# Moving the score products behind the projection, and the state's low part to GpSimd, in a retention phase

## The diff under test

It changes the VALUE tiles in four places. The two score products are issued after the whole projection, not inside it. ScalarE splits the next x and weights at the tile's start, and rounds the scores after the values, not ahead of them. VectorE splits the next x and weights at the tile's start, and makes v_lo ahead of s_lo. The low part of the state, state_lo, is made by GpSimd in place of VectorE. QK and GATE tiles keep their order.

```diff
--- before.py
+++ after.py
@@ -979,7 +979,14 @@
             pool.memset(power[:, :], -0.5).then_inc(power_set, 1)
             pool.wait_ge(power_set, 1)
 
+            def split_state(n):
+
+                pool.wait_ge(state_hi_ready, n + 1)
+                pool.tensor_tensor(state_lo[:, :, :], state[:, :, :], state_hi[:, :, :].bitcast(F32), ALU.subtract
+                                   ).then_inc(state_split, 1)
+
             with pool.Fori(0, HEADS) as h:
+                split_state((T + 1) * h)
                 with pool.Fori(0, T) as t:
                     g = h * T + t
                     pool.wait_ge(mean_ready, g + 1)
@@ -987,6 +994,7 @@
                     pool.tensor_scalar(var_eps[:, :], mean_var[:, 1:2], 1.0, EPS, ALU.mult, ALU.add).then_inc(var_ready, 1)
                     pool.wait_ge(var_ready, g + 1)
                     pool.tensor_tensor(rstd[:, :], var_eps[:, :], power[:, :], ALU.pow).then_inc(rstd_ready, 1)
+                    split_state((T + 1) * h + t + 1)
 
         def w_chunk(buf, i, par):
 
@@ -1017,6 +1025,10 @@
             def one_pass(kind, h, p, slot, after):
                 def tile(t, par, i, more):
                     g, G = h * T + t, p * T + t
+                    act.wait_ge(projected, G)
+                    s.passed(act)
+                    split_x(0 if isinstance(t, int) and t == T - 1 else t + 1, 1 - par)
+                    split_w(1 - slot, i, par)
                     if kind == VALUE:
                         act.wait_ge(qk_transposed, g + 1)
                         act.wait_ge(mixed, g)
@@ -1026,13 +1038,6 @@
                         act.wait_ge(outer_ready, g)
                         act.wait_ge(qk_landed[par], 8 * (g - par) + 16)
                         act.activation(k_hi[:, :, :], qk_in[par][:, 2:4, :], ACT.Copy).then_inc(k_hi_ready, 1)
-                    act.wait_ge(projected, G)
-                    s.passed(act)
-                    split_x(0 if isinstance(t, int) and t == T - 1 else t + 1, 1 - par)
-                    split_w(1 - slot, i, par)
-                    if kind == VALUE:
-                        act.wait_ge(masked, g + 1)
-                        act.activation(s_hi[:, :], scores[:, :], ACT.Copy).then_inc(s_hi_ready, 1)
                     act.wait_ge(projected, G + 1)
                     if kind == GATE:
                         act.wait_ge(gate_stored[par], 8 * (g - par))
@@ -1046,6 +1051,8 @@
                                        ACT.Copy, scale=decay_sb[:, ds(3 * h + 1, 1)]).then_inc(consumed, 1)
                     else:
                         act.activation(v_hi[:, :], ps_p[par][:, :], ACT.Copy).then_inc(consumed, 1)
+                        act.wait_ge(masked, g + 1)
+                        act.activation(s_hi[:, :], scores[:, :], ACT.Copy).then_inc(s_hi_ready, 1)
 
                 def half(j):
                     if j == 0:
@@ -1077,11 +1084,6 @@
             dve.wait_ge(x_hi_ready, 1)
             split_x(0, 0)
             dve.wait_ge(consts_landed, 32)
-
-            def split_state(n):
-                dve.wait_ge(state_hi_ready, n + 1)
-                dve.tensor_tensor(state_lo[:, :, :], state[:, :, :], state_hi[:, :, :].bitcast(F32), ALU.subtract
-                                  ).then_inc(state_split, 1)
 
             def rope_tile(h, t, par, G):
                 g = h * T + t
@@ -1102,12 +1104,11 @@
                 dve.wait_ge(rope_parts, 3 * (g + 1))
                 dve.tensor_tensor(out[:, :, :, :], out[:, :, :, :], sin_part[:, :, :, :], ALU.add).then_inc(roped, 1)
 
-            def retain_tile(h, t, par, G, split_next_x, split_next_w):
+            def retain_tile(h, t, par, G):
                 g = h * T + t
                 dve.wait_ge(q_hi_ready, g + 1)
                 dve.tensor_tensor(q_lo[:, :, :], ps_t[:, 0:2, :], q_hi[:, :, :].bitcast(F32),
                                   ALU.subtract).then_inc(q_split, 1)
-                split_state((T + 1) * h + t)
                 dve.wait_ge(k_hi_ready, g + 1)
                 dve.tensor_tensor(k_lo[:, :, :], qk_in[par][:, 2:4, :], k_hi[:, :, :].bitcast(F32),
                                   ALU.subtract).then_inc(k_split, 1)
@@ -1115,14 +1116,12 @@
                 dve.wait_ge(mixed, g)
                 dve.tensor_tensor(scores[:, :], ps_s[:, 0:P], mask_sb[:, ds(h, 1), :].rearrange("p a n -> p (a n)"),
                                   ALU.mult).then_inc(masked, 1)
-                split_next_x()
+                dve.wait_ge(consumed, G + 2)
+                dve.tensor_tensor(v_lo[:, :], ps_p[par][:, :], v_hi[:, :].bitcast(F32), ALU.subtract
+                                  ).then_inc(v_split, 1)
                 dve.wait_ge(s_hi_ready, g + 1)
                 dve.tensor_tensor(s_lo[:, :], scores[:, :], s_hi[:, :].bitcast(F32), ALU.subtract
                                   ).then_inc(s_split, 1)
-                dve.wait_ge(consumed, G + 2)
-                dve.tensor_tensor(v_lo[:, :], ps_p[par][:, :], v_hi[:, :].bitcast(F32), ALU.subtract
-                                  ).then_inc(v_split, 1)
-                split_next_w()
                 dve.wait_ge(mixed, g + 1)
                 dve.bn_stats(stats[:, :], ps_o[:, :]).then_inc(stats_ready, 1)
                 dve.wait_ge(stats_ready, g + 1)
@@ -1149,24 +1148,15 @@
 
                 def tile(t, par, i, more):
                     G = p * T + t
-
-                    def split_next_x():
-                        dve.wait_ge(x_hi_ready, G + 2)
-                        split_x(0 if isinstance(t, int) and t == T - 1 else t + 1, 1 - par)
-
-                    def split_next_w():
-                        dve.wait_ge(w_hi_ready, G + T + 1)
-                        split_w(1 - slot, i, par)
-                    if kind == VALUE:
-                        retain_tile(h, t, par, G, split_next_x, split_next_w)
-                        return
-                    split_next_x()
-                    split_next_w()
+                    dve.wait_ge(x_hi_ready, G + 2)
+                    split_x(0 if isinstance(t, int) and t == T - 1 else t + 1, 1 - par)
+                    dve.wait_ge(w_hi_ready, G + T + 1)
+                    split_w(1 - slot, i, par)
                     if kind == QK:
                         rope_tile(h, t, par, G)
+                    elif kind == VALUE:
+                        retain_tile(h, t, par, G)
                 over_tiles(dve, tile, lambda j: None)
-                if kind == VALUE:
-                    split_state((T + 1) * h + T)
             passes(dve, one_pass)
 
         @blk.tensor
@@ -1182,21 +1172,17 @@
                         last.then_inc(qk_transposed, 1)
                     pe.wait_ge(x_split, G + 1)
                     pe.wait_ge(consumed, G)
-                    def score():
-                        pe.wait_ge(qkT_ready, g + 1)
-                        pe.wait_ge(masked, g)
-                        for j in range(2):
-                            last = pe.matmul(ps_s[:, 0:P], qkT[:, 2 + j, :], qkT[:, j, :], start=j == 0, stop=j == 1)
-                        last.then_inc(scored, 1)
-
                     for c in range(DC):
                         last = three_pass(pe, ps_p[par][:, :], x_hi[par][:, c, :], x_lo[par][:, c, :],
                                           w_hi[slot][:, c, :], w_lo[slot][:, c, :], c == 0, c == DC - 1)
-                        if kind == VALUE and c == DC // 2:
-                            score()
                     last.then_inc(projected, 1)
                     if kind != VALUE:
                         return
+                    pe.wait_ge(qkT_ready, g + 1)
+                    pe.wait_ge(masked, g)
+                    for j in range(2):
+                        last = pe.matmul(ps_s[:, 0:P], qkT[:, 2 + j, :], qkT[:, j, :], start=j == 0, stop=j == 1)
+                    last.then_inc(scored, 1)
                     pe.wait_ge(state_split, (T + 1) * h + t + 1)
                     pe.wait_ge(q_split, g + 1)
                     pe.wait_ge(normed_ready, g)
```

## The computation

```python
proj = h @ w_in                       # q, k, v, g
q = rope(q, pos); k = rope(k, pos) * (RET_DK ** -0.5)
scores = einsum('bhncd,bhnmd->bhncm', qc, kc) * intra_decay
intra = einsum('bhncm,bhnme->bhnce', scores, vc)
def step(state, inp):
    qn, kn, vn = inp
    cross = einsum('bhcd,bhde->bhce', qn * q_dec, state)
    state = state * chunk_dec + einsum('bhcd,bhce->bhde', kn * k_dec, vn)
    return state, cross
o = intra + cross                     # then normalized per row, times silu(g), @ w_out
```

## The kernel as it stood

| | before |
|---|---|
| time, median of 3 runs | 3397.13 us (3395.65 to 3401.19) |
| profiled execution: its time, its span | 3397.13 us, 3395.5 us |
| TensorE matmul busy | 2953.2 us (87%) |
| VectorE busy | 1892.1 us (56%) |
| ScalarE busy | 1379.5 us (41%) |
| GpSimd busy | 774.7 us (23%) |
| stretch 574 to 767 us (a VALUE pass and parts of its neighbours): PE, DVE, ACT, POOL busy | 188.89, 145.10, 79.52, 11.85 us |

### Its profile

How to read it: one execution, slowest core, us unless ns; L and a number is a source line. 1 busy time by engine, 2 the same in 40 slices (tenths; PEclk the granted TensorE clock), 3 DMA queues, 4 the chain that set the end, 5 groups by cost and what they waited for, 6 DMA issues and landing times. The chain is left out here.

```text
span 3395.5 us, 53425 instructions
## 1 busy us (share of the span) xinstructions
PE 2953.2 (87%) x16322; PEld 2528.8 (74%) x16323; DVE 1892.1 (56%) x2855; ACT 1379.5 (41%) x2388; POOL 774.7 (23%) x826
## 2 busy tenths in 40 slices
PE   6999999999999999779999499999869589999700
PEld 5887888778878887568888398888759478889600
DVE  6547754775477547621221655676547777665433
ACT  5334433443344334421111156666524266665411
POOL 1000000000000000000000244565534265554332
PEclk8999999999999999889999599999979699999955
DMA  5323332323232323432332477898667479887455
GB/s 186 110 81 118 102 109 85 120 97 109 82 123 97 110 89 113 152 129 93 104 106 81 136 256 279 293 326 300 228 229 262 158 276 323 315 309 276 176 187 195
DMA packets 332190, 587.34 MB, mean 173 GB/s; under 512 B 23104, under 2 KB 206912, under 8 KB 332096
## 3 DMA queue, kind: packets, MB, share of 16 engines
q1 hardware_dynamic: 294944, 450.92, 39.1%
q0 software_dynamic: 37152, 135.28, 11.2%
HBM read 427.27 MB, written 158.86 MB: 173 GB/s over the span
## 5 line engine op out<-in xcount | busy, mean ns | idle before, releaser
L57 PE MATMUL ret_ps_p<-ret_w_hi,ret_x_hi 128*128 128x512 f32 x1536 | 611.5, 398 | 14.7 <-DVE ret_x_lo L1070 11.4
L59 PE MATMUL ret_ps_p<-ret_w_hi,ret_x_lo 128*128 128x512 f32 x1536 | 599.8, 390 | 0.0
L58 PE MATMUL ret_ps_p<-ret_w_lo,ret_x_hi 128*128 128x512 f32 x1536 | 599.5, 390 | 0.0
L57 PE MATMUL moe_ps_gu<-moe_gu_hi,moe_x_hi 128*128 128x256 f32 x1520 | 431.5, 284 | 3.5 <-DVE moe_x_lo L553 2.8
L58 PE MATMUL moe_ps_gu<-moe_gu_lo,moe_x_hi 128*128 128x256 f32 x1520 | 429.0, 282 | 0.0
L59 PE MATMUL moe_ps_gu<-moe_gu_hi,moe_x_lo 128*128 128x256 f32 x1520 | 429.0, 282 | 0.0
L463 POOL TENSOR_TENSOR moe_dn_lo<-moe_raw_down,moe_dn_hi 128x1024 fp32r<-128x1024 f32 x128 | 364.7, 2868 | 17.9 <-ACT moe_dn_hi L498 17.1
L1070 DVE TENSOR_TENSOR ret_x_lo<-hT,ret_x_hi 128x1024 fp32r<-128x1024 f32 x193 | 235.8, 1222 | 235.1 <-ACT ret_x_hi L1009 234.4
L57 PEld LDWEIGHTS ret_ps_p<-ret_w_hi,ret_x_hi 128*128 128x128 f32 x1536 | 289.4, 188 | 73.6 <-DVE ret_x_lo L1070 12.5
L59 PEld LDWEIGHTS ret_ps_p<-ret_w_hi,ret_x_lo 128*128 128x128 f32 x1536 | 288.9, 188 | 61.4
L58 PEld LDWEIGHTS ret_ps_p<-ret_w_lo,ret_x_hi 128*128 128x128 f32 x1536 | 289.6, 189 | 56.3
(11 more groups left out here) (220 smaller groups left out, 5701.7 us busy)
## 6 DMA issues: line engine op xcount, KB each, us to landing
moe_raw_gate<-in_moe_w_gate SPq DMA_DIRECT2D x64, 1024.0 KB, 7.4
moe_raw_up<-in_moe_w_up SPq DMA_DIRECT2D x64, 1024.0 KB, 10.9
moe_raw_down<-in_moe_w_down SPq DMA_DIRECT2D x64, 1024.0 KB, 10.3
expert_rows<-moe_y POOLq DMA_DIRECT2D x95, 512.0 KB, 7.5
raw<-in_ret_w_in SPq DMA_DIRECT2D x20, 1024.0 KB, 9.8
qk_rows<-ret_qk_out SPq DMA_DIRECT2D x64, 256.0 KB, 2.1
ret_qk_out<-qk_rows SPq DMA_DIRECT2D x64, 256.0 KB, 3.1
gate_rows<-ret_gate SPq DMA_DIRECT2D x64, 256.0 KB, 2.0
```

The costliest lines, as they stand in the source:

```text
L57: pe.matmul(out, x_hi, w_hi, start=first, stop=False)
L58: pe.matmul(out, x_hi, w_lo, start=False, stop=False)
L59: return pe.matmul(out, x_lo, w_hi, start=False, stop=last)
```

## Forecast, written ahead of the run

TensorE was taken to set the pace, about 10.1 us a tile. 0.46 + 1.58 against 1.85 gains 0.19 us a tile, 12 us over 64 tiles, up to 20 with the restart; taking 10 us gave 3387 us, between 3376 and 3404.

## Measured

New time over old: 1.014, so slower.

| | before | after |
|---|---|---|
| time, median of 4 runs each | 3399.16 us | 3446.74 us (3440.54 to 3454.40) |
| ratio to before | | 1.014, 95% interval 1.0109 to 1.017 |
| span of the profiled execution | 3395.5 us | 3440.8 us |
| last product with the gate starts (end of the retention phase) | 1410.2 us | 1452.6 us |
| from there to the end | 1985.3 us | 1988.2 us |

The change made the kernel 1.4% slower; 3387 us had been forecast. The retention phase ends 42.4 us later (0.66 us for each of 64 tiles of the VALUE passes); only 2.9 us is lost behind it. TensorE has the same work (busy 2953.2 us before, 2953.7 after) at the same mean granted clock (0.933 and 0.934), so neither explains the loss.

The account below looks back on a forecast made before the run.

Parts of the forecast that it names:

- TensorE's hole ahead of the product of scores and values: In steady value tiles: 0.22 us lost plus 0.10 us restart; predicted to nearly close, gaining 0.19 us a tile, 12 us overall.
- the 1.85 us summed: Data path from the projection's end: scores landing 0.60, mask 0.28, v_lo 0.69, s_lo 0.28 less some overlap, about 1.85 us.
- the overlap that it spoke of: In the data path's sum, s_lo's 0.28 us behind v_lo was to count less some overlap, given no size.
- the forecast 2.34 to 3.46: Time in us expected for state_lo's subtraction on GpSimd, ending between 15.0 and 16.2 us into the tile.
- It mostly fits, with VectorE busy beside it a little tight: GpSimd's state_lo ends 15.0 to 16.2 us after the tile's start, needed near 16.1; so 10 us of gain taken.
- the order of VectorE and ScalarE otherwise moves only work with slack: In value tiles, the other reorderings on VectorE and ScalarE were taken to move only work with slack; no size given.
- The strongest way to the other side: GpSimd needs 4 us beside busy VectorE; TensorE waits half a microsecond more per tile, near 3412 us; slower given 0.20.

## Review

### Why the prediction was wrong

**The main cause.** While GpSimd computes the part of the state that moved to it, a VectorE subtraction with both inputs in SBUF stands still. GpSimd's subtraction took 2.62 us in a steady tile; VectorE's split of the next x (x_lo, a subtraction too) fell into it and took 3.39 us instead of 1.22. The new order had put this split ahead of q_lo, the low part of q, which the products of q with the state need. So q_lo came 2.2 us later, and TensorE, which sets the pace, stood 0.7 to 0.8 us ahead of the state products in each steady tile. With that part given back to VectorE and all else as changed, the retention phase ended 53.3 us earlier (1399.3 against 1452.6 us of the span), and the kernel took 3406.1 us instead of 3446.7, though it carried an assertion, in the mixture of experts, that costs 11.7 us by itself.

**What held, and how far.** The prediction had the scores behind the projection nearly close TensorE's hole ahead of the product of scores and values, for 0.19 us a tile and 12 us in all. With the move to GpSimd taken out, the phase ended 10.9 us earlier than before the change; counted from its first product with the gate, which leaves out what ran ahead of it, 9.2 us, or 0.14 us a tile. These are readings of single traces; by the medians the gain is 5.3 us, with intervals that overlap. So the direction held in the traces and the size came near, but the hole only narrowed: in that variant's trace the product came 0.40 us behind the last state product, where it had come 0.45 us behind before and a follower comes 0.23 us behind, and TensorE's waits there summed to 22.0 us against 30.5. The path of the data took longer than the 1.85 us summed: in that tile 1.99 us went by from the issue of the scores (650.52) to the product (652.51). The four durations that the sum named, 0.60, 0.28, 0.69 and 0.28, give 1.85 already with nothing off for the overlap that it spoke of. In the changed kernel the hole is gone, but there the larger hole ahead of it gives the low parts of values and scores the time.

It also held that GpSimd's state_lo comes in time: it took 2.62 us, within the forecast 2.34 to 3.46, and was ready at 648.46 us, before the score products began at 649.01. With the x split moved out of the way, where tiles are shorter, it was ready at 641.31 us, 0.8 us before the first state product (642.11).

**The step that failed.** "It mostly fits, with VectorE busy beside it a little tight": the prediction asked whether a busy VectorE would slow GpSimd, and put what GpSimd does to VectorE at nothing. It was the latter that counted: 3.39 - 1.22 = 2.17 us on VectorE in each steady tile, less the 1.2 us of state_lo that it was spared. So the step "the order of VectorE and ScalarE otherwise moves only work with slack" failed with it: the x split, moved ahead of q_lo and stretched, had no slack left, and VectorE became the engine that TensorE waits for. The strongest way to the other side, a late state_lo at 3412 us, named the wrong delay and fell 35 us short; its own half microsecond in 64 tiles, added to 3387 us, would have given 3419.

**Two things together.** Neither part alone loses this time. With state_lo on GpSimd and the old order, the phase ended at 1410.6 us against 1410.2 before (3.1 us more when counted from its first product with the gate): the old order put q_lo first, and what was held, k_lo (the low part of k) at 2.29 us instead of 0.42, had slack. That kernel's time, 3422.9 us, lies 11.5 us above that of the kernel before with the assertion alone, and the trace does not show where, so a loss of up to that size from this part alone stays possible. With state_lo on GpSimd and the changed kernel's x split moved behind s_lo, the low part of the scores, the phase ended at 1402.0 us. The loss of 42.4 us is the new order's gain of 10.9 us and 53.3 us for GpSimd's subtraction in the place that the new order leaves to it.

**Hold, not lateness.** In a variant with state_lo on VectorE, a GpSimd subtraction of the same size whose result nobody reads, at the same point of the tile, again stretched the x split to 3.38 us and made the kernel 119.9 us longer (3525.9 against 3406.1 us). No engine waits for that result, so the hold is not a dependence between the two.

**What the trace before had shown.** The mixture of experts runs the same pair of operations. VectorE's subtraction there, over the whole trace (ns, min/median/max); then one GpSimd line (two subtractions in a row) and a VectorE subtraction of the same kind that began inside it (start us, us):
```profile
L547 DVE TENSOR_TENSOR moe_gu_lo<-moe_raw_gate,moe_gu_hi x124: 1208/1222/3490, 1949.9 to 3180.8; 128x1024 fp32r<-128x1024 f32 x124
...
2336.00 6.30 POOL L463 TENSOR_TENSOR moe_dn_lo<-moe_raw_down,moe_dn_hi 128x1024 fp32r<-128x1024 f32 x2
...
2340.49 2.89 DVE L547 TENSOR_TENSOR moe_gu_lo<-moe_raw_up,moe_gu_hi 128x1024 fp32r<-128x1024 f32 x1
```
A median of 1.22 us beside a longest of 3.49 us points to an instruction that is sometimes stopped whole; the page's mean of 1406 ns looks like a mild slowing. The pair of lines shows the stop: the VectorE subtraction ended at 2343.38 us, 1.08 us after GpSimd's second (2342.30), just as x_lo ended 1.08 us after state_lo in the changed kernel. And the time held counts as busy, not as a wait: with the change x_lo's busy time rose by 132.6 us, and the list of waits has no line of VectorE waiting for GpSimd's state_lo.

The Trainium skill, SBUF — State Buffer, sections "SBUF: two separate sides" and "Who interferes with whom", says that a VectorE instruction with two SBUF inputs contends with a GpSimd instruction that reads SBUF, that whichever starts first keeps the shared ports for its whole length while the other is blocked, and that a VectorE instruction with at most one SBUF input, outside the modes that use two ports, does not contend. The traces agree: with state_lo on GpSimd in the old order, k_lo with two SBUF inputs was stretched to 2.29 us, and q_lo, with one input in PSUM, kept its 0.42 us beside the same GpSimd instruction. The product with the gate, two SBUF inputs, which VectorE had begun before GpSimd, kept its 0.69 us; GpSimd's subtraction begun during it took 2.62 us, against 2.39 us where VectorE stood idle as it began (the changed kernel, 234.60 us).

### What to carry to other kernels

Moving an elementwise operation from VectorE to GpSimd is not free for VectorE. Before doing it, look which VectorE instruction will run beside it. Here those with both inputs in SBUF (x_lo, k_lo) waited for the end of a GpSimd subtraction that reads SBUF, and one that reads PSUM (q_lo) did not, so put the latter, or work with slack, in that place: with x_lo moved out of it, the phase ended 50.6 us earlier. And read the longest duration of a group, not only its mean, before calling an engine idle.

### What was not expected of the hardware

A held instruction shows as a long one: k_lo, 0.42 us alone, was recorded with 2.29 us and no idle time before it. And the hold is nearly all or nothing: x_lo, 1.22 us alone, ended 1.08 us after GpSimd's instruction did, so almost none of it was done beside it.
